# Own rotary tables and row scales kept on the chip, x rows asked for first, a block's values in one slot, the last heads' products on GpSimd, and a later place for two w_down loads

### What is the reference?

```python
h = _rmsnorm(x, pre_mix_g[l])
proj = h @ w_in[l]
q, k, v, gu, gv = jnp.split(proj, splits, axis=-1)
q = _apply_rope(q.reshape(B, S, 2 * N_DIFF_HEADS, DIFF_HEAD_DIM), cos, sin)
k = _apply_rope(k.reshape(B, S, 2 * N_DIFF_HEADS, DIFF_HEAD_DIM), cos, sin)
...
attn_out = _diff_attention(q, k, v, lam, lambda_init, subln_g[l])   # (softmax(q1 k1) - lam softmax(q2 k2)) v, RMS norm per head
gmlp_out = _spatial_gating(gelu(gu), gelu(gv), ...)                 # u * (W_s LayerNorm(v) + b), chunks of 128 positions
mix = jnp.concatenate([attn_out, gmlp_out], axis=-1) @ w_out[l]
x = x + _rmsnorm(mix, post_mix_g[l])
h = _rmsnorm(x, pre_ffn_g[l])
f = (silu(h @ w_gate[l]) * (h @ w_up[l])) @ w_down[l]
x = x + _rmsnorm(f, post_ffn_g[l])
```

### Which lines change?

Five edits.

1. Two more position loads bring the core's own two chunks over all partitions, and `angles(0)`, `angles(1)` with their sines make `tb[0]` and `tb[1]` in place. The four sets that are stored to `tab_scr` for all 16 chunks are made after the third query rotation. r of the two own chunks is laid on the diagonals of four 128x128 tiles, and a product with ones on PE, in fp32, spreads it over the partitions in PSUM; DVE copies it to `rb`. The stores of r to `r_scr` come later, all three in one place. The queries use three pairs of banks, the other two are for these products.
2. ACT asks for rows of x at once; POOL asks for wq's last piece, xT of chunk 1 and gm2 (in two halves) only when four x tiles have landed. The squares of tiles 8 to 11 move behind the layer norm, and `root(2)` behind wv's scaling.
3. All 32 value products of a block stand in its even slot, and the 16 products of a projection unit are split 11 and 5. Gate products and biases get other places, with four buffers `vlnb`.
4. For head halves 8 to 15, the square and the two products at the end go to POOL, with places of their own for the small results.
5. `load_down(0)` stands behind gate/up piece 6 and `load_down(1)` behind piece 11; both stood ahead of piece 5.

```diff
 # SP
+        load_pos(1)
+        e.dma_start(out=identb[:], in_=ident_d).then_inc(ident_in, 16)
+        for i in range(2, 6):
+            load_pos(i)
...
-        store_tables(0)
-        e.wait_ge(tab_out[0], 32)
-        load_tables(0)
-        load_tables(1)
-        for i in range(1, 4):
+        for n in range(3):
+            shuffle_queries(n)
+        for i in range(4):
             store_tables(i)
-        store_r(0)
-        broadcast_r(0)
-        shuffle_queries(0)
-        shuffle_queries(1)
-        store_r(1)
-        broadcast_r(1)
-        for n in range(2, 8):
+        for n in range(3, 8):
             shuffle_queries(n)
...
-        store_r(2)
+        for c in range(3):
+            store_r(c)
         e.wait_ge(u_done, 16)
         e.dma_start(out=cat_scr, in_=catT).then_inc(cat_out, 16)
 # POOL
-        for g in range(1, 4):
+        for g in range(1, 3):
             e.dma_start(out=wq[:, g, :, :], in_=wq_d[g]).then_inc(wq_in[g], 16)
+        for b in range(2):
+            e.wait_ge(xtok_in[b], 32)
+        e.dma_start(out=wq[:, 3, :, :], in_=wq_d[3]).then_inc(wq_in[3], 16)
         e.dma_start(out=xT[1][:], in_=xT_d[1]).then_inc(xT_in[1], 16)
...
-        e.wait_ge(pos_read, 4)
+        e.wait_ge(pos_read, 6)
+        e.wait_ge(tab_out[2], 32)
         e.dma_start(out=gm[3], in_=wgm_d[3]).then_inc(gm_in[3], 16)
...
+        def head_square(f):
+            b = f % 8
+            e.wait_ge(o_comb, f - 7)
+            e.tensor_tensor(oacc[:, b, 4:8, 0:128], oacc[:, b, 0:4, 0:128], oacc[:, b, 0:4, 0:128], ALU.mult).then_inc(o_sq, 1)
+        def head_finish(f):
+            b, qc = f % 8, f % 2
+            head = 4 * (f // 8) + b // 2
+            o = oacc[:, b, 0:4, 0:128]
+            e.wait_ge(o_rs_set, f + 1)
+            e.tensor_tensor(o, o, o_rsl[:, f - 8, :].unsqueeze(2).to_broadcast([128, 4, 128]), ALU.mult).then_inc(o_sq, 1)
+            e.wait_ge(o_sq, pool_done[f])
+            e.tensor_tensor(ob[:, 4 * qc:4 * qc + 4, head * 128:(head + 1) * 128], o,
+                            gscb.unsqueeze(1).to_broadcast([128, 4, 128]), ALU.mult).then_inc(head_done, 1)
...
         for p in range(NGU, 4 * NG):
             e.wait_ge(u_mm if (p - NGU) % 2 else g_mm, last_use(p - NGU))
             load_piece(p)
+            if p == 6:
+                e.wait_ge(d_hb, NT)
+                for b in range(2):
+                    e.wait_ge(x1_out[b], 64)
+                load_down(0)
+            if p == 11:
+                e.wait_ge(x1_ready, NT)
+                load_down(1)
 # PE
+        def r_broadcast(c):
+            e.wait_ge(r_diag, c + 1)
+            e.matmul(ps[:, 6 + c, :], onesf, rdiag.rearrange("p t q -> p (t q)"), start=True, stop=True).then_inc(rb_mm, 1)
...
+        GATES = {3: 1, 5: 2, 6: 3, 8: 4, 9: 5, 10: 6, 12: 7, 13: 8}
...
             if e2 == 0:
-                if s >= 1 and (b >= 1 or j >= 1) and (j < LAST or b == 0):
-                    kv_half(j + 1 if b else j, (b - 1) % 8, 1)
+                if (b >= 1 or j >= 1) and (j < LAST or b == 0):
+                    kv_part(j + 1 if b else j, (b - 1) % 8, 1)
                 if s >= 2:
-                    values(s // 2 - 1, 0)
-            else:
-                if s >= 2:
-                    values(s // 2 - 1, 1)
-                if j < LAST:
-                    kv_half(j + 1, b, 0)
+                    values(s // 2 - 1)
+            elif j < LAST:
+                kv_part(j + 1, b, 0)
 # ACT
+        sines(0)
+        square(0)
+        square(1)
+        sines(1)
+        square(2)
+        square(3)
+        root(0)
+        for i in range(2, 6):
             sines(i)
...
+        for T in range(8, 12):
+            square(T)
+            if T < 10:
+                load_xtok(T + 2)
         e.wait_ge(ln_ssq, NT)
...
+        root(2)
...
                 if i == 0 and s % 2 == 0 and s >= 4:
-                    e.wait_ge(av_mm, s - 2)
+                    e.wait_ge(av_mm, s // 2 - 1)
 # DVE
+        def r_diagonals(c):
+            e.wait_ge(r_ready, c + 1)
+            if c >= 1:
+                e.wait_ge(rb_mm, c)
+            for t in range(4):
+                ins = e.tensor_scalar(rdiag[:, t, :], identf, r[:, 4 * c + t:4 * c + t + 1], None, ALU.mult)
+            ins.then_inc(r_diag, 1)
+        def scale_own_tables(c):
+            e.wait_ge(own_tab, c + 1)
+            e.wait_ge(rb_mm, c + 1)
+            e.tensor_copy(rb[c], ps[:, 6 + c, :]).then_inc(rb_copied, 1)
...
+            if f >= 8:
+                e.tensor_tensor(o, o, o2, ALU.add).then_inc(o_comb, 1)
+                return
...
+        def head_variance(f):
+            e.wait_ge(o_sq, squares_done[f])
+            chain(e.reduce_sum(o_ssql[:, f - 8, :], oacc[:, f % 8, 4:8, 0:128], AX.X))
+            e.tensor_scalar(o_ssql[:, f - 8, :], o_ssql[:, f - 8, :], 1.0 / 128, SUBLN_EPS, ALU.mult, ALU.add).then_inc(o_var, 1)
```

258 lines of the change are left out of this document (150 added, 108 removed).

### Where does the old version spend its time?

The page is one execution under the profiler, slowest core; times in us unless marked ns, Lnnn a source line. Parts: engine busy times, 40 slices in busy tenths (PEclk is TensorE's granted clock), DMA queues, the critical chain, the costliest instruction groups (busy, mean ns, idle before and its releaser), DMA issues.

```text
span 3271.6 us, 52254 instructions; the slowest of 8 cores (3260.9 to 3271.6 us)
## 1 busy us (share of the span) xinstructions
PE 2951.8 (90%) x19733; PEld 1497.7 (46%) x20096; DVE 1454.8 (44%) x2227; ACT 1253.2 (38%) x1516; POOL 96.1 (3%) x188
## 2 busy tenths in 40 slices
PE   2167999999999998999999999969989999999996
PEld 0023355555555554555555555544434444444442
DVE  2145355555656547534343434367323333333327
...
GB/s 176 182 92 46 116 94 165 117 155 126 150 131 149 107 88 120 57 64 62 64 60 67 60 65 62 70 92 149 154 111 55 77 76 75 76 76 76 75 61 195
DMA packets 86082, 326.39 MB, mean 100 GB/s; under 512 B 24656, under 2 KB 43344, under 8 KB 58192
## 3 DMA queue, kind: packets, MB, share of 16 engines
...
...
## 4 chain that ended last, share of the span: by engine, by line
PE 82%; DMA 6%; DVE 4%; issue 3%; another core or an unknown queue 2%; ACT 2%; SPq 1%; POOL 0%; DVEq 0%; ACTq 0%; POOLq 0%
PE ps L661 14%; PE ps L627 13%; PE ps L630 13%; PE ps L750 9%; PE ps L646 9%; PE ps L765 9%; PE ps L742 9%; PE ps L714 3%; DMA r_scr<-r 2%; PE ps L601 1%; DMA tab_scr<-tabstb 1%; DMA gub<-w_gate_up 1%; PE ps L588 1%; DMA rba<-r_scr 1%
## 5 line engine op out<-in xcount | busy, mean ns | idle before, releaser
L923 ACT ACTIVATE Eb<-ps 128x1024 bf16<-128x1024 f32 x512 | 495.6, 1020 | 390.0 <-PE ps L661 371.2
L923 ACT ACTIVATE Ea<-ps 128x1024 bf16<-128x1024 f32 x512 | 495.8, 1021 | 382.8 <-PE ps L661 361.9
L1183 DVE TENSOR_TENSOR oacc<-ps,oacc 128x774 f32<-128x774 f32 x240 | 231.0, 962 | 243.7 <-PE ps L661 243.2
L627 PE MATMUL ps<-xTb,wk 128*128 128x512 bf16 x961 | 233.1, 385 | 8.8 <-DVE rt L1157 3.7
L630 PE MATMUL ps<-wv,xTa 128*128 128x512 bf16 x962 | 228.3, 380 | 9.1 <-DVE Vpa L1168 2.5
L630 PE MATMUL ps<-wv,xTb 128*128 128x512 bf16 x960 | 228.8, 380 | 3.9 <-DVE rt L1160 0.6
L627 PE MATMUL ps<-xTa,wk 128*128 128x512 bf16 x963 | 228.4, 380 | 3.2
L966 ACT ACTIVATE sgta<-ps 128x512 f32<-128x512 f32 x44 | 26.3, 597 | 517.7 <-PE ps L742 517.7
L1334 DVE TENSOR_TENSOR acc<-ps,acc 128x512 f32<-128x512 f32 x288 | 196.9, 690 | 52.4 <-DVE acc L1334 36.3
L646 PE MATMUL ps<-qT,Kcb 64*128 64x512 bf16 x512 | 176.6, 385 | 28.0 <-ACT Eb L923 7.1
L646 PE MATMUL ps<-qT,Kca 64*128 64x512 bf16 x512 | 174.8, 383 | 22.6 <-ACT Ea L923 3.7
...
## 6 DMA issues: line engine op xcount, KB each, us to landing
gub<-w_gate_up POOLq DMA_DIRECT2D x44, 1024.0 KB, 10.4
...
xtoka<-x_all POOLq DMA_DIRECT2D x26, 1024.0 KB, 7.0
xtokb<-x_all POOLq DMA_DIRECT2D x26, 1024.0 KB, 7.1
wda<-w_down POOLq DMA_DIRECT2D x12, 1024.0 KB, 16.6
wdb<-w_down POOLq DMA_DIRECT2D x10, 1024.0 KB, 20.3
...
```

The source lines that it names most:

```text
L627: ins = e.matmul(ps[:, bank, :], wk[:, u // 2, k, (u % 2) * 128:(u % 2 + 1) * 128], X[:, k, :], start=k == 0, stop=k == KC - 1)
L923: e.activation(Eb[s // 2 % 2][:, 2 * (s % 2) + i, :], ps[:, 2 * i:2 * i + 2, :].rearrange("p a b -> p (a b)"), AF.Exp, scale=0.125).then_i ...
L1183: e.tensor_tensor(o2, p2, o2, ALU.add)
```

### How fast was the old version?

| | us |
|---|---|
| median of three runs | 3276.79 (3268.57 to 3294.72) |
| the profiled execution | 3273.47 |
| its span on the slowest core | 3271.6 |
| the same of the other cores | 3260.9 to 3271.4 |
| PE busy | 2951.8 (90%) |
| DVE busy | 1454.8 (44%) |
| ACT busy | 1253.2 (38%) |
| POOL busy | 96.1 (3%) |

### What was predicted before the run?

PE was taken to bound most of the span, above all the attention loop, but not the stages around it. Terms 39 + 70 + 17 + 11 = 137 us off 3273.5 gave 3136 us, range 3098 to 3192.

### Did it help?

Change in run time: -3.7%.

The changed kernel takes 3164.6 us (median of three runs, 3160.27 to 3164.76), 0.963 of the time before (95% interval 0.956 to 0.970). The forecast was 3136 with a range of 3098 to 3192: the range holds it, the forecast itself asked for 29 us more than came. The profiled execution took 3164.64 us, its slowest core is core 7 with a span of 3163.1.

A forecast was written before the change was run, and what follows sets the result against it.

The forecast's parts named there:

- the loop: Attention loop: values in one slot cut the period from 6.86 to 6.57 us, 70 us gained (bounds 50 to 78).
- the start: Everything before the first scores: the new order of work gains 39 us (bounds 20 to 60).
- Rival 3: Attention loop: another wait keeps the period at 6.86 us; 3206 us, chance 0.08.
- rival 4: Attention loop: each block's values wait for the eviction before, making the kernel slower; 3336 us at 0.8 us late, chance 0.04.
- Last heads: Last eight blocks: products on GpSimd bring evictions to 5.3 us apart; 21 less 4, 17 us gained (0 to 22).
- Rival 2: Last heads: GpSimd and DVE hold each other up, so that term is gone; 3155 us, chance 0.14.
- w_down: FFN: later w_down loads remove a 10.52 us wait and lower clock behind it; 11 us gained (8 to 14).
- Rival 1: Start: the new chain is as long as the old round trips and gives nothing; 3175 us, chance 0.14.
- Three rotations and one scaling, done at 85: Start, on DVE: from the first rotation at 69, three rotations of 4.35 and one scaling of 3.2 us end at 85.
- Rows 6 and 7 asked for at 127 and 129, landed at 151: Start: x rows 6 and 7 share the queues with released weights and take 22 us, landing at 151.
- Gate products and squares fill time in which PE waited for DVE: +1: Stage behind the first gate-half product: spread gate products and four squares ahead of the u GELUs cost only 1 us.
- The store of r ahead of the key shuffles: +6: Before the first scores: SP's third store of r delays the key shuffles, costing 6 us.

The follow-up runs named there:

- b_values: The kernel before with only the 32 value products in the even slot and projection units split 11 and 5; 3199.0 us.
- a_split8: The changed kernel with projection units split 8 and 8 again, values still in one slot; 3170.1 us.
- a_down_early: The changed kernel with the two w_down loads back ahead of gate/up piece 5; 3169.6 to 3173.1 us, 0.968 of before.
- a_angles: The changed kernel with DVE's angle sets 2 and 3 ahead of the third query rotation; 3145.8 to 3147.3 us, 0.961 of before.
- a_weights: The changed kernel with gm0 and wk (4 MB) asked for only behind the last query rotation; 3174.5 and 3176.6 us, 0.967 of before.
- a_gating: The changed kernel with squares of rows 8 to 11 inside the layer norm's tiles, third gate product one tile later; 3165.5 to 3168.7 us.
- a_best2: The changed kernel with a_angles, a_weights, a_r2_late, squares of rows 4 to 7 before the sines, those of 8 to 11 and third gate product moved; 3144.2 to 3151.2 us.
- a_r2_late: The changed kernel with the third store of r behind the key shuffles of chunk 0 in SP's queue; 3145.5 and 3149.0 us, 0.962 of before.

### Why was the prediction right and where it failed?

The range held because the largest term, the loop, came as reckoned, while the start gave a quarter of what was taken. By one of the prediction's own signs, a start that ends later than 380, the start was wrong: the first scores stand at 385.5.

**Loop, right.** The cause named, the second half of the values holding the exponentials' buffer, is shown by two runs together: b_values makes the loop's two edits alone, and a_split8 takes one of them, the split, back and keeps all but some 10 us. The period was put at 6.57 and is 6.55. The size is less sure than it looks: 80 us on core 6 of b_values, 67.5 on core 7 of the changed kernel, whose two stalls bring it close to the 70. Rival 3 (the period stays) fell with it, and rival 4 too: PE waited for no eviction of values in the loop.

**Last heads, right, with the size from two errors that cancel.** The term was 21 less 4. The evictions gave 17.9: products cost 1.04 and 1.18 us against the 1.25 taken, but the pace is 5.65 against 5.3. L1311 and L1324 cost 0.48 and 0.34 us more per head beside GpSimd; without these 0.82 the pace would be an estimated 4.83, below the 5.3 taken. The 4 us for heads finished behind the last eviction did not come: from it to the first product of the second output half there are 15.8 us after and 16.0 before. Rival 2 is there in this small form only. The Trainium skill, GPSIMD Engine Reference, section 1 (Specifications), names DVE instructions in a 2-port mode or with two SBUF inputs as those that contend with GpSimd. The trace agrees only in that some DVE instructions are held: the two that were, L1311 and L1324, work on 128x4 numbers within SBUF with one input each, and in which mode they ran no row shows; a reduction (0.68 us) and a reciprocal (0.20) beside a product were not held, and the instructions with two SBUF inputs stood beside no product on this core.

**w_down, right.** 13.2 us for 11, in the bounds of 8 to 14; a_down_early gives 12.5 and brings the wait back.

**Start, wrong.** It gave 9.8 us for 39, outside its own bounds of 20 to 60, and alone makes up the 29 us by which the forecast missed (the other terms' misses cancel). Rival 1, the start giving nothing, stood at 3175, and the result lies nearer to it than to the forecast. Four steps failed; the third is read from the traces alone:

- *Three rotations and one scaling, done at 85.* It was 100.6. The step counted DVE's instructions and left out that the third rotation writes the buffer which the first query's shuffle still reads. a_angles shows that these 15.45 us were on the path.
- *Rows 6 and 7 asked for at 127 and 129, landed at 151.* They were asked for 13 us later, behind the step above, and landed at 162.8 and 173.2: 22 and 30 us, the last one 8 more than taken. a_weights shows the reason, the weights beside them: without 4 MB of these, 9 and 11 us.
- *Gate products and squares fill time in which PE waited for DVE: +1.* It was +5.8. From the first gate-half product to the layer norm's last tile nothing changed (92.0 us after, 92.1 before), though PE waits 17.2 us there for a bias at the third gate product. The time is lost behind that tile: PE's ninth u product comes 30.9 us later (288.66 to 319.60), against 25.0 before (313.21 to 338.25). The squares, which stand there on ACT, are not the cause by a_gating and a_best2. What the trace shows in their place are the gate products' new places. PE stands 6.61 us for a bias that DVE adds behind the last tile, then works at a lower clock (a granted 0.64 from 292.4 to 297.8, 1.00 at the same place before), so that 16 u products take 5.64 us instead of 3.62, and ahead of the ninth u product it has six u products and four gate products to do instead of five and two. The first two rows are of after, the others of before:

```profile
291.43 1.01 PE L634 MATMUL ps<-wsT,vlnb 128*128 128x128 bf16 x8 [6.61 <-DVE gvf L1206]
292.23 5.64 PE L667 MATMUL ps<-xTa,gm 128*128 128x512 bf16 x16
```

```profile
316.71 0.61 PE L573 MATMUL ps<-wsT,vlnba 128*128 128x128 bf16 x8 [0.96 <-DVE gvf L1109]
317.16 3.62 PE L601 MATMUL ps<-xTa,gm 128*128 128x512 bf16 x16
```

- *The store of r ahead of the key shuffles: +6.* It was 8.9 on the slowest core, and five others waited 14.0 to 16.0 us. Place and cause were right, a_r2_late takes the wait away. On core 7 the store took its 11.07 us while the DMA engines were almost idle (a share of 0.04 from 364 to 375), so full queues are not its reason there; on cores 0, 2 and 5 the store took about 8 us and the last key shuffle landed 12.4 to 14.4 us after it was asked for, behind the 2 MB store of catT.

What joins the first two, and on some cores the fourth, is shown by the same 32 KB shuffles in three stretches of the changed kernel (70 to 100, 100 to 127 and 137 to 174 us; size, and median time to landing):

```profile
qT<-ksta SPq DMA_DIRECT2D x8, 32.0 KB, 15.6
...
qT<-ksta SPq DMA_DIRECT2D x8, 32.0 KB, 1.9
...
qT<-kstb SPq DMA_DIRECT2D x7, 32.0 KB, 39.8
```

and by the load of the DMA engines in these stretches (the share is the last number but one):

```profile
80.00:100.00 20.00, 18.46 (x84) 8.04 (x82) 4.45 (x8) 0.00 (x0) 0.00 (x0) 0.97 0.88 171
100.00:120.00 20.00, 2.05 (x10) 0.73 (x8) 13.15 (x27) 3.77 (x5) 0.00 (x0) 0.63 0.19 66
...
140.00:160.00 20.00, 3.86 (x18) 1.57 (x16) 0.00 (x0) 2.26 (x4) 0.00 (x0) 0.65 1.02 194
```

a_weights shows that the load is the cause, at least of the second: with 4 MB of weights out of the way the same shuffles and rows land early. The prediction had priced loads that it saw on the chain, and let the small ones go at nothing, though the engines were as full in the start of the kernel before (a share of 0.86 from 0 to 221.1 us), and its query shuffles already took 8.8 and 6.6 us there (medians, 150 to 222 us). The Trainium skill, DMA: Bandwidth & Descriptors, section "Queues, rings and completion order", says that a DMA engine takes turns between its queues by whole packets; by this a small transfer is not pushed aside but pays a round of the large ones for each of its packets. The order of 1.9, 15.6 and 39.8 us agrees; no run here tells the packets of the queues apart.

What stays open: how the gate stage's 5.8 us divide between the late bias, the lower clock and the products put behind it, since no run moves the gate products back; the two stalls of PE on core 7 of the changed kernel; and the long loop of core 1 in a_weights.
